# Moving the activations' buffers 128 bytes ahead of the weights' within a 512-byte line

### What is the reference?

```python
h = x
h = h + parallel_mixer(rmsnorm(h, g_mix), w_in, ...)     # gated linear attention | retention, then @ w_out
h = h + cross_attention(rmsnorm(h, g_x), rmsnorm(mem, g_mem), w_q, w_kv, w_o)   # 4 heads, 256 memory tokens
h = h + square(relu(rmsnorm(h, g_ffn) @ w1)) @ w2        # hidden width 4096
return rmsnorm(h, g_final)
```

### Which lines change?

`line_pad` shrinks from 24 to 8 columns. `own_x`, `a0_lo` and `a0_hi` (2048 columns in all) are placed ahead of the weight ring, with a pad of 32 columns (128 bytes) behind them. In the second region a pad of 96 columns is put ahead of `a1_hi`, `a1_lo`, `yc`, the mixer's buffers and the memory's rows, and one of 32 columns ahead of the weight slots there, so that these return to the weights' place. No instruction is added or taken out.

```diff
-LINE_PAD = 24
+LINE_PAD = 8
+LINE, SHIFT = 128, 32
...
         sb("line_pad", [P, LINE_PAD])
+        own_x, a0_lo = split_in_place("own_x", [P, D])
+        a0_hi = sb("a0_hi", [P, D], F32R)
+        sb("shift", [P, SHIFT])
...
         h = sb("h", [P, D])
-        own_x, a0_lo = split_in_place("own_x", [P, D])
-        a0_hi = sb("a0_hi", [P, D], F32R)
...
         with ExitStack() as r2:
+            sb("back", [P, LINE - SHIFT], F32, r2)
             a1_hi = sb("a1_hi", [P, D], F32R, r2)
             a1_lo = sb("a1_lo", [P, D], F32R, r2)
             yc = sb("yc", [P, 2 * D], F32, r2)
...
             with ExitStack() as ff:
+                sb("ff_shift", [P, SHIFT], F32, ff)
                 w_raw1, w_lo1 = split_in_place("w_raw1", [P, 4, UNIT], ff)
```

### What does the profiler show before the change?

The page is one execution under the profiler, slowest core; times in us unless marked ns, Lnnn a source line. Parts: engine busy times, 40 slices in busy tenths (PEclk is TensorE's granted clock), DMA queues, the critical chain, the costliest instruction groups (busy, mean ns, idle before and its releaser), DMA issues.

```text
span 334.0 us, 4876 instructions; the slowest of 8 cores (332.4 to 334.0 us)
## 1 busy us (share of the span) xinstructions
PE 325.6 (98%) x1884; PEld 283.2 (85%) x1884; DVE 263.2 (79%) x325; ACT 233.8 (70%) x337; POOL 9.7 (3%) x11
## 2 busy tenths in 40 slices
PE   8899999999999999999999999999999999999993
PEld 8799999988888888899998888887788888888883
DVE  2588798899779766998898485977988997797754
ACT  4579998774678537558774584766789977797713
POOL 0000000000000019000000000000000000000000
PEclk9999999999999999999999999999999999999999
DMA  7999995159500030758799969929999999999401
GB/s 196 297 319 317 325 345 191 69 195 292 215 7 1 2 126 2 251 190 314 224 339 322 346 189 302 341 102 292 332 352 340 346 341 359 343 342 343 176 1 63
DMA packets 13671, 78.90 MB, mean 236 GB/s; under 512 B 1648, under 2 KB 2128, under 8 KB 5584
## 3 DMA queue, kind: packets, MB, share of 16 engines
q1 hardware_dynamic: 13360, 78.38, 70.3%
q10 hardware_dynamic: 288, 0.22, 0.2%
HBM read 78.06 MB, written 0.52 MB: 235 GB/s over the span
## 4 chain that ended last, share of the span: by engine, by line
PE 90%; DMA 3%; DVE 3%; ACT 1%; SPq 1%; issue 1%; DVEq 0%; ACTq 0%
PE ps L1568 27%; PE ps L1570 27%; PE ps L1569 27%; DMA w_raw<-wk_in 3%; PE ps L1767 3%; PE ps L1799 2%; DVE w_parts L1100 1%; PE ps L1807 1%; PE ps L1829 1%; PE ps L1632 0%; SPq L591 0%; PE ps L1820 0%; PE ps L1601 0%; PE ps L1629 0%; SPq L587 0%
## 5 line engine op out<-in xcount | busy, mean ns | idle before, releaser
L661 ACT ACTIVATE w_parts<-w_raw 128x2048 fp32r<-128x2048 f32 x40 | 75.6, 1909 | 0.6 <-DMA w_raw<-w_in 0.5
L1100 DVE TENSOR_TENSOR w_parts<-w_raw,w_parts 128x2048 fp32r<-128x2048 f32 x24 | 54.8, 2289 | 6.7 <-ACT w_parts L661 6.4
L1568 PE MATMUL ps<-w_parts,a_hi 128*128 128x512 f32 (+1 forms) x132 | 51.5, 390 | 0.6 <-issue 0.4
L1569 PE MATMUL ps<-w_parts,a_hi 128*128 128x512 f32 x120 | 46.8, 390 | 0.0
L661 ACT ACTIVATE w_hi<-w_raw 128x2048 fp32r<-128x2048 f32 x22 | 41.6, 1911 | 1.8 <-DMA w_raw<-w_in 1.8
L1569 PE MATMUL ps<-w_raw_lo,a_hi 128*128 128x512 f32 (+1 forms) x100 | 38.1, 381 | 0.0
L1568 PE MATMUL ps<-w_hi,a_hi 128*128 128x512 f32 x88 | 35.0, 398 | 0.2
L1100 DVE TENSOR_TENSOR w_raw_lo<-w_raw,w_parts 128x2048 fp32r<-128x2048 f32 x15 | 33.8, 2285 | 1.3 <-ACT w_parts L661 1.3
L1568 PE MATMUL ps<-w_parts,xt_hi 128*128 128x272 f32 x112 | 32.4, 289 | 0.0
L1570 PE MATMUL ps<-w_parts,xt_raw_lo 128*128 128x272 f32 x112 | 31.9, 284 | 0.0
L1569 PE MATMUL ps<-w_parts,xt_hi 128*128 128x272 f32 x112 | 31.8, 284 | 0.0
(11 more groups left out here) (236 smaller groups left out, 729.3 us busy)
## 6 DMA issues: line engine op xcount, KB each, us to landing
w_raw<-w_in SPq DMA_DIRECT2D x62, 1024.0 KB, 12.0
xr_raw<-xr_in SPq DMA_DIRECT2D x7, 512.0 KB, 9.0
xt_raw<-xt_in SPq DMA_DIRECT2D x6, 512.0 KB, 7.4
w_raw<-wk_in SPq DMA_DIRECT2D x3, 528.0 KB, 10.7
mem_raw<-mem_in SPq DMA_DIRECT2D x1, 1024.0 KB, 6.0
w_raw<-wk_in SPq DMA_DIRECT2D x2, 264.0 KB, 4.2
own_x<-first_in SPq DMA_DIRECT2D x2, 256.0 KB, 5.3
xt_raw<-first_in SPq DMA_DIRECT2D x2, 256.0 KB, 6.4
```

The source lines that it names most:

```text
L661: return A.activation(dst, src, ACT.Copy, scale=scale)
L1100: V.tensor_tensor(lo_of(u), raw_of(u), hi_of(u).bitcast(F32), ALU.subtract).then_inc(w_lo_ready, 1)
L1568: T.matmul(dst, a_hi, b_hi, start=start, stop=False)
L1569: T.matmul(dst, a_hi, b_lo, start=False, stop=False)
```

### How long did it take before?

| | before |
|---|---|
| measured time, median of 3 | 335.52 us |
| time of the profiled execution | 335.75 us |
| span in the profile (slowest core; the cores' range) | 334.0 us (332.4 to 334.0) |
| PE busy | 325.6 us (98%), 1884 matmuls |
| PE weight load busy | 283.2 us (85%) |
| VectorE, ScalarE busy | 263.2 us (79%), 233.8 us (70%) |
| chain that ended last | PE 90%, DMA 3%, VectorE 3%, ScalarE 1% |
| granted TensorE clock of core 3 | 0.999 |
| 128x512 matmuls with a_hi, a_lo or own_x_lo | 124 + 120 + 92 + 88 + 80 + 48 + 44 + 40 = 636 |

### What did the forecast say?

The prediction took TensorE (PE) to bound the kernel, with 90% of the chain that ended last. Its sum was 335.52 + 0 = 335.5 us, leaned slightly lower for the 7 ns to 335.4 us, range 334.0 to 336.6.

### Faster or slower?

New time over old: 1.0069, so slower.

The changed kernel took 338.17 us (median of 6 runs, 338.0 to 338.49), the kernel before 335.59 us beside it. The ratio is 1.0069, with a 95% interval from 1.0053 to 1.0085: 0.7% slower. Some executions of these kernels were some per cent longer, with a lower granted clock on one die or both; every time and ratio here is of the undisturbed ones.

A forecast was written before the change was run, and what follows sets the result against it.

The forecast's parts named there:

- PE bounds the kernel, and only addresses change: Whole kernel: PE is busy 325.6 of 334.0 us, and its instructions, their number and order stay the same.
- The gap between matmuls does not follow the relative place: Key projection: six matmuls take 0.73 us at both places, so relative operand place changes nothing within 1.7 ns.
- ScalarE and VectorE read and write moved tiles at unchanged distances: ScalarE and VectorE work: moved tiles keep their distances to each other, and hardly any of it is on the chain.
- The 7 ns of the first matmul of a triple may be a clash of reads and may fall: L1568 with a_hi: first matmul 397 against 390 ns; if a clash, 212 x 7 = 1.5 us back, 334.0 us.
- The way to the other side: Second and third matmuls of triples: 424 go from 390 to 397 ns, 3.0 us, 338.5 us; slower had chance 0.22.

### Why was the prediction wrong?

**The main cause.** The change put the activations and the memory 128 bytes away from the weights modulo 256 bytes, and at that distance a 512-column matmul takes 4.4 ns longer from start to start (228.1 to 232.5 ns; the same on all eight cores). 732 matmuls are of that kind, 3.2 us of PE time on an engine that is 98% busy. The time went from 335.59 to 338.17 us, ratio 1.0069. With everything at the activations' new place and no distance, the kernel took as long as before (ratio 1.0000); with the distance and the old place it stayed slow (1.0084); with the activations behind instead of ahead as slow (1.0081); with 256 bytes of distance the loss was gone (0.9986). With a0 alone shifted, a0's matmuls took 395 ns and a1's 391 in the same run.

**"PE bounds the kernel, and only addresses change": right.** The order and number of instructions stayed, and PE's busy time, 325.6 to 328.6 us, carried the difference.

**"The gap between matmuls does not follow the relative place": the step that failed.** It was read from the key projection, where six matmuls of 256 and 272 columns took 0.73 us at one place and 0.73 us at the next, and then used for the moved matmuls, which have 512 columns. For these it is false: 228.1 ns at distance 0, 232.5 at 128 bytes. For the key projection it holds within some 2 ns, and at the distance in question too, which those two windows did not contain. Its distances are the same in all eight kernels, and over all of them (120 to 168 starts for each figure) its matmuls take from start to start, at distances of

| | 0 | 128 | 256 | 384 bytes |
|---|---|---|---|---|
| 272 columns | (first product, waits for loads) | 125.7 | 125.6 | 125.2 ns |
| 256 columns | 117.7 | 117.0 | 118.1 | 117.4 ns |

So reading the key projection more finely would not have shown the loss; what failed was to carry it over to another width. The memory keys, with 256 columns, say the same: at 128 bytes they got 1.0 ns faster where the 512-column matmuls got 4.4 ns slower. That the width alone makes the difference is not shown, as these stages differ in more than it. An experiment that a kernel already holds is worth only as much as its shape resembles the one in question.

**"ScalarE and VectorE read and write moved tiles at unchanged distances": right.** Their busy time stayed within 0.4 us (263.2 to 263.1 and 233.8 to 233.4).

**"The 7 ns of the first matmul of a triple may be a clash of reads and may fall": wrong.** They are there in every kernel run: 397 against 390 ns before, 401 against 394 after, 397 against 390 with 256 bytes of distance. They don't fall with any of the places. They are hardly in the pace either: in the kernel before, the next matmul starts 228.3 ns after a first one and 227.9 ns after a second one, so the 1.5 us that 212 x 7 ns promised were not there to be won, and no lean towards the faster side could be drawn from them.

**The way to the other side.** The prediction named one: shifted operands touch two 512-byte lines at other moments, and 424 matmuls go from 390 to the 397 ns of the first of a triple, 3.0 us, 338.5 us. The direction came true, but 338.5 lies near the measured 338.17 us by luck: it was all 732 matmuls with 4.4 ns, the first of each triple among them (397 to 401 ns), and a line of 512 bytes is not the measure, since 256 bytes of distance cost nothing. Its chance, 0.22, and the upper end of the range, 336.6 us, were too low: with 732 matmuls on the path, 1 ns on each is 0.7 us, so that the range should have been as wide as the unresolved 1.7 ns make it, 1.2 us to either side, and more for a shape that was not measured.

**The mechanism behind the distance.** In the trace the load of the next stationary operand begins together with the stream of the current matmul. The weight loads of the kernel before and the matmul that runs beside the second of them (start us, duration us):

```profile
269.90 0.19 PEld L1568 LDWEIGHTS ps<-w_hi,a_hi 128*128 128x128 f32 x1
270.13 0.19 PEld L1569 LDWEIGHTS ps<-w_parts,a_hi 128*128 128x128 f32 x1
```

```profile
270.13 0.39 PE L1568 MATMUL ps<-w_hi,a_hi 128*128 128x512 f32 x1
```

Both begin at 270.13 us, and for 0.19 of the 0.23 us until the next start the load of 128 columns from the one buffer runs beside the stream of 512 from the other. The Trainium skill's page "TensorE: Matmul & The Clock Gate", section "Back-to-back issue gap", says that the spacing of matmuls in a stream is set by the load and the matmul together; these rows fit that, with a load beside each matmul and 227.0 ns where 512 columns alone are 213.3 (an estimate, 512 columns at 2.4 GHz). The section's own figure for 512 columns, about 131 ns, is not what these rows have; the measured 227.0 ns holds here. The page "SBUF — State Buffer" of the Trainium skill, section "SBUF: two separate sides", says that on the engines' side TensorE never waits for another. The traces agree as to this loss: it needs no second engine. While ScalarE and VectorE were both idle (under 5% of the step each), these matmuls took 227.0 ns from start to start before the change and 232.8 after (42 and 47 of them); while both were busy, 227.9 and 232.5 ns (some 400). That the load and the stream hinder each other's reads when their addresses differ by 128 bytes modulo 256 fits the 512-column matmuls of all eight kernels, but no run took one of the two away, and the 256-column matmuls don't show it. So it is inferred and not shown.

### What carries over to other kernels?

Where TensorE is busy throughout with 512-column float32r matmuls, keep the stationary and the moving buffer at distance 0 or 256 bytes modulo 512 (0 was tried at two places, 384 and 320 bytes), and not at 128: that is 4.4 ns of 228 for each matmul, 2%. Take the cost of a placement from matmuls of the same width as those that move. Before judging a change of addresses, multiply the smallest time the trace resolves by the number of matmuls on the path; averages over some hundreds of starts resolve a tenth of a nanosecond where two windows resolve 1.7 ns.

### What did the runs show of the hardware that was not expected?

- The time of a 512-column matmul depends on the distance of its two operands modulo 256 bytes: at 0, 64, 128 and 256 bytes 228.1, 229.2, 232.5 and 227.9 ns from start to start, and at 128 bytes alike ahead and behind. It did not depend on the common place: 384 or 320 bytes, 228.1 and 227.9 ns.
- For the 256-column matmuls of the memory keys 64 bytes of distance is the best of those tried: 122.1, 117.7, 121.1 and 122.1 ns at 0, 64, 128 and 256. It is not a rule of the width: the 256-column matmuls of the key projection, with the activations as stationary operand, take 117.5 ns at 192 bytes and 117.7 at 0, and its 272-column ones 124.1 at 192 and 125.6 at 256. (192 is the memory keys' 64 seen from the same side, moving minus stationary modulo 256.) Why stays open. Giving only the memory's rows 64 bytes would be worth 192 x 4.4 ns less the 96 x 1.1 ns of its 512-column matmuls, 0.7 us, an estimate by these numbers; that was not tried.
